# Attention values with V as the stationary operand in column halves, normalised after the product by spread reciprocal sums

## What was changed

The units come in pairs, the two groups `g` of one head number `p`. The product now has 64 columns of V stationary and the turned probabilities streaming (128 columns); head `g` writes partitions 64g to 64g+63 of the accumulator, so the result has features on partitions at once. Per job, TensorE spreads the reciprocal sums (times gate) over 64 partitions each by eight products of a broadcast column with the identity, ScalarE copies them out, and VectorE multiplies. The compressed branch is a product of its own per query tile, added by VectorE. The transposes and identity products at the end are gone. Turned probabilities have four buffers where they had two; the score bank follows `g`.

```diff
@@ -62,11 +62,7 @@
 NSLOT = 3
 NW = 4
 NWS = 8
-FINALS = [(3, "d"), (0, "d"), (2, "d"), (1, "d"), (2, "n"), (0, "n"), (1, "n"), (3, "n")]
-FINAL_AT = [27, 29, 43, 45, 77, 79, 83, 90]
-FINAL_SPLIT = 6
 Y_ODD = (4, 5, 6, 7, 0, 1, 2, 3)
-FINAL_SUM = 96
 MISC = 60
 
 
@@ -155,8 +151,8 @@
             den_ok num_ok pv_mm vw_ok cn_mm isc_r isc_mm t1_mm t1_ev sel_mm sel_ev tm_mm tms_mm
             bt_ev pct_ev bt_mm bs_mm qb_ok ix_r ixc_mm dsb_in dsb_mm cmp_ev cmpt_mm cmpt_ev ixs_ev
             pn_ok dsd_ev pb_mm pb_ev pt_mm pt_ev kc_ok pc_mm vf_mm vf_ev pc_n pct_mm q_sc q_mm kv_out
-            q_te q_t q_of q_o of_mm y_mm std_ok yv_in ys_ok yr_ok yn_ok yg_ok gb_in act_step std_in stats_ok cen_v y_hi nx_ok sg_e ws_ok
-            smp_v smp_a hd_fin smp_y gate_e isc_used sc_ok pe_ok pc_x pc_e q_e dve_step w_lo conv_ok q_g
+            q_te q_t q_r q_o of_mm y_mm std_ok yv_in ys_ok yr_ok yn_ok yg_ok gb_in act_step std_in stats_ok cen_v y_hi nx_ok sg_e ws_ok
+            smp_v smp_a hd_fin smp_y gate_e isc_used sc_ok pe_ok pc_x pc_e q_e dve_step w_lo conv_ok q_g r_ok
             sq_mu""".split()
         sm = {n: sem(n) for n in names}
         gat = [sem(f"gathered{i}") for i in range(5)]
@@ -301,7 +297,7 @@
         CACHE_SLOT = slot_of(c)
         pair_tiles(0, ("qn0", "qn1", "qn2", "qn3"), "w_lo_p")
         c = len(chunks) - 1
-        chunks[c] = (chunks[c][0], ("q_of", len(FINALS)))
+        chunks[c] = (chunks[c][0], ("q_g", 4 * QT))
         SCRATCH_SLOT = slot_of(c)
 
         def out_rows(slot, c0):
@@ -596,9 +592,9 @@
         tmpc = att[:, 3072:3584]
         Pb = [att[:, 3072 + 512 * i:3584 + 512 * i] for i in range(4)]
         PTb = [att[:, 5120 + 512 * i:5632 + 512 * i] for i in range(2)]
-        otok = {("s", n): tm[:, :, P * SLOTS.index(x):P * SLOTS.index(x) + P] for n, x in enumerate(("kc", "vc"))}
-        otok.update({("w", n): tm[:, :, P * SLOTS.index(x):P * SLOTS.index(x) + P] for n, x in enumerate(("ks", "kd"))})
-        otok.update({("d", n): ymix[:, n, 0:S].rearrange("x (p c) -> x p c", p=NP) for n in range(2)})
+        PTb_d = [ymix[:, i, 0:S] for i in range(2)]
+        PTb_n = [att[:, 512 * i:512 * i + 512] for i in range(2)]
+        part = flat[:, BEHIND:BEHIND + 512]
         cache = {"c": cbuf[:, :].rearrange("p (t x) -> p t x", t=NT),
                  "x": ring[:, KEYS_SLOT, :].rearrange("p (t x) -> p t x", t=NT),
                  "y": ring[:, CACHE_SLOT, :].rearrange("p (t x) -> p t x", t=NT)}
@@ -611,8 +607,8 @@
 
         units = []
         jobs = []
-        turns = [0, 1] * NH
-        last_turns = [0, 1, 0, 0, 1, 0, 0, 1, 0, 0, 1, 0, 1, 1, 1, 1]
+        turns = [0, 0, 1, 1] * NP
+        last_turns = [0, 0, 1, 1, 0, 0, 0, 0, 1, 1, 0, 0, 1, 1, 1, 1]
         for branches, pairs in ((("d",), ((3, 0), (2, 1))), (("s", "w"), ((2, 0), (1, 3)))):
             for pair in pairs:
                 for br in branches:
@@ -623,25 +619,41 @@
                         units.append((i, p, g, br, max(0, i - 2) if br == "w" else 0, len(jobs) + n))
                     jobs += [(i, br) for i in pair]
         EARLY, APART, TOKENS_D = len(units) - 26, 3, len(units) - 5
-        assert len(FINALS) == 2 * QT
         first_of = {}
         last_of = {}
         for u, x in enumerate(units):
             first_of.setdefault(x[5], u)
             last_of[x[5]] = u
 
-        def otok_of(o):
-
-            return otok[jobs[o][1], o % 2]
-
-        def final_jobs(f):
-
-            i, kind = FINALS[f]
-            return [o for o, (n, br) in enumerate(jobs) if n == i and (br == "d") == (kind == "d")]
-
-        def final_bank(f):
-
-            return ps[7] if f == len(FINALS) - 1 else ps[4]
+        def turned_home(u):
+
+            if u % 4 < 2:
+                return PTb[u % 2]
+            return PTb_d[u % 2] if units[u][3] == "d" else PTb_n[u % 2]
+
+        def acc(o):
+
+            return ps[5 + o % 2]
+
+        ends = {}
+        for o, (i, br) in enumerate(jobs):
+            ends[last_of[o] + 4] = ("sums", o)
+        for o, (i, br) in enumerate(jobs):
+            if br == "s":
+                assert last_of[o] + 8 not in ends
+                ends[last_of[o] + 8] = ("compressed", o)
+        END_AT = sorted(ends)
+        end_no = {ends[t]: n for n, t in enumerate(END_AT)}
+
+        def by_pair(x):
+
+            return x[:, :].rearrange("x (p q) -> x p q", p=NP)
+
+        def of_job(o):
+
+            i, br = jobs[o]
+            k = NP if br == "d" else 0
+            return ymix[:, k:k + NP, P * i:P * i + P]
 
         cm = mixc
         ytm = flat[:, 0:4 * D].rearrange("p (i d) -> p i d", i=QT)
@@ -1090,8 +1102,6 @@
                                 pe.wait_ge(sm["free_a"], g - 1)
                                 pe.wait_ge(sm["free_b"], g - 1)
                                 split_pass((g, g + 1), (0,), hi, lo, ready, ks=ks)
-                                if n_ln == 2:
-                                    final_added(2 * QT - 1)
                             continue
                         if i >= 4:
                             pe.wait_ge(sm["free_b" if half else "free_a"], g + i - 3)
@@ -1364,8 +1374,6 @@
                         pe.wait_ge(sm["bt_ev"], n0 + st)
                     else:
                         pe.wait_ge(sm["pct_ev"], 1)
-                    if st == 0 and n0:
-                        pe.wait_ge(sm["q_of"], 2 if n0 == 4 else 4)
                     for b in range(2):
                         for t in range(2):
                             last = tr(ps[4][0:key_rows, 256 * b + P * t:256 * b + P * t + P], src_of(2 * (2 * st + b) + t), P)
@@ -1495,7 +1503,13 @@
                     pe.wait_ge(sm["kz_ok"], 2)
                 if u == first_of[4]:
                     pe.wait_ge(sm["kz_ok"], 6)
-                mm(ps[u % 2][:, 0:P * (i + 1 - k0)], big[:, L[f"q{'d' if br == 'd' else 'n'}{p}"], P * i:P * i + P],
+                if u - 2 in ends:
+                    kind, x = ends[u - 2]
+                    if kind == "sums":
+                        pe.wait_ge(sm["q_r"], x + 1)
+                    else:
+                        pe.wait_ge(sm["q_g"], end_no[kind, x] + 1)
+                mm(ps[g][:, 0:P * (i + 1 - k0)], big[:, L[f"q{'d' if br == 'd' else 'n'}{p}"], P * i:P * i + P],
                    KZ["k" + br][:, g, P * k0:P * (i + 1)]).then_inc(sm["q_mm"], 1)
 
             def unit_turned(u):
@@ -1507,58 +1521,40 @@
                     last = tr(ps[2 + u % 2][:, P * b:P * b + P], Pb[u % 4][:, P * b:P * b + P], P)
                 last.then_inc(sm["q_t"], 1)
 
-            def unit_values(u):
-                i, p, g, br, k0, o = units[u]
+            def pair_values(u):
+
+                i, p, _, br, k0, o = units[u]
                 if u == first_of[o] and o >= 2:
-                    pe.wait_ge(sm["q_g"], o - 1)
-                pe.wait_ge(sm["q_te"], u + 1)
-                c = P * p + HD * g
+                    pe.wait_ge(sm["q_g"], end_no["sums", o - 2] + 1)
+                pe.wait_ge(sm["q_te"], u + 2)
                 for b in range(i + 1 - k0):
-                    v = tm[:, k0 + b, P * VS[br] + HD * g:P * VS[br] + HD * g + HD]
-                    last = mm(ps[5 + o % 2][:, c:c + HD], PTb[u % 2][:, P * b:P * b + P], v,
-                              start=(b == 0), stop=(b == i - k0))
-                last.then_inc(sm["q_o"], 1)
-
-            def final_begun(f):
-
-                i, kind = FINALS[f]
-                for p in range(NP):
-                    mm(final_bank(f)[:, P * p:P * p + P], VCb[:, p, :], PcT[:, P * i:P * i + P], start=(p == 0))
-
-            def final_added(f):
-
-                o = final_jobs(f)[-1]
-                pe.wait_ge(sm["q_g"], o + 1)
-                for p in range(NP):
-                    last = mm(final_bank(f)[:, P * p:P * p + P], otok_of(o)[:, p, :], ident[:, :], start=False)
+                    for g in range(2):
+                        r = slice(HD * g, HD * g + HD)
+                        v = tm[:, k0 + b, P * VS[br] + HD * g:P * VS[br] + HD * g + HD]
+                        last = mm(acc(o)[r, P * p:P * p + P], v, turned_home(u + g)[:, P * b:P * b + P],
+                                  start=(p == 0 and b == 0), stop=(b == i - k0))
+                        if b == i - k0:
+                            last.then_inc(sm["q_o"], 1)
+
+            def end_of(t):
+
+                kind, o = ends[t]
+                pe.wait_ge(sm["q_sc"], min(t + 1, len(units)))
+                if t > len(units):
+                    pe.wait_ge(sm["q_r"], o)
+                if kind == "sums":
+                    pe.wait_ge(sm["r_ok"], o + 1)
+                    for p in range(NP):
+                        for g in range(2):
+                            last = mm(ps[1][HD * g:HD * g + HD, P * p:P * p + P],
+                                      rrec[o % 2][:, 2 * p + g:2 * p + g + 1].to_broadcast([P, HD]), ident[:, :])
+                else:
+                    pe.wait_ge(sm["vf_ev"], 1)
```

(120 more changed lines are left out.)

## The program it belongs to

```python
def masked_softmax(s, mask):
    ...
    return e / jnp.maximum(jnp.sum(e, axis=-1, keepdims=True), 1e-30)
...
    o_c = jnp.einsum('btgrj,bjgd->btgrd', p_c.astype(vc.dtype), vc)
...
    o_s = jnp.einsum('btgrnp,btgnpd->btgrd', p_s.astype(sel.dtype), sel[..., 1, :])
...
    o_w = jnp.einsum('btgrl,blgd->btgrd', p_w.astype(kw.dtype), kw[:, :, 1])
    o_n = (gates[..., 0:1] * o_c + gates[..., 1:2] * o_s + gates[..., 2:3] * o_w).astype(qn.dtype).reshape(bn, tq, -1)
...
    o_d = jnp.einsum('btgrk,btkgd->btgrd', p_d.astype(sel_d.dtype), sel_d[:, :, :, 1]).reshape(bn, tq, -1)
    return jnp.concatenate([o_n, o_d.astype(qn.dtype)], axis=-1)
```

## The kernel as it stood

| what | value |
|---|---|
| time, median of 3 runs | 1464.41 us (1463.18 to 1472.62) |
| the profiled execution's own time | 1471.16 us |
| its span | 1469.3 us |
| mean granted TensorE clock | 0.989 |
| TensorE matmul busy | 1413.2 us (96%) |
| TensorE weight load busy | 1336.6 us (91%) |
| VectorE busy | 751.3 us (51%) |
| ScalarE busy | 501.1 us (34%) |
| GpSimd busy | 404.6 us (28%) |

### Profiler output for the unedited kernel

The page is one execution under the profiler, slowest core; times in us unless marked ns, Lnnn a source line. Parts: engine busy times, 40 slices in busy tenths (PEclk is TensorE's granted clock), DMA queues, the critical chain, the costliest instruction groups (busy, mean ns, idle before and its releaser), DMA issues. The chain is left out here.

```text
span 1469.3 us, 27103 instructions
## 1 busy us (share of the span) xinstructions
PE 1413.2 (96%) x11095; PEld 1336.6 (91%) x11095; DVE 751.3 (51%) x1378; ACT 501.1 (34%) x992; POOL 404.6 (28%) x478
## 2 busy tenths in 40 slices
PE   6999998999999999999899989999999999999996
PEld 5999975899999999999799867888999999999996
DVE  3425767577334343345689755434485343343435
ACT  3322124355213132133532445665454033130311
POOL 3014523464011020027735471022663010010102
PEclk9999999999999999999999989999999999999998
DMA  4343070031313213122421153202133132231301
GB/s 151 119 112 115 30 230 6 3 115 58 116 60 114 103 70 115 58 65 63 125 37 38 51 178 105 59 1 58 61 112 116 58 115 100 74 115 58 115 30 59
DMA packets 87195, 123.84 MB, mean 84 GB/s; under 512 B 24438, under 2 KB 42302, under 8 KB 87040
## 3 DMA queue, kind: packets, MB, share of 16 engines
q1 hardware_dynamic: 82048, 107.00, 22.7%
q0 software_dynamic: 5024, 15.10, 3.4%
HBM read 115.62 MB, written 8.57 MB: 85 GB/s over the span
## 5 line engine op out<-in xcount | busy, mean ns | idle before, releaser
L1034 PE MATMUL ps<-xh,ring_lo 128*128 128x260 f32 (+2 forms) x2496 | 505.2, 284 | 1.4 <-ACT big L1609 1.4
L1034 PEld LDWEIGHTS ps<-xh,ring_lo 128*128 128x128 f32 (+2 forms) x2496 | 384.0, 187 | 3.3 <-ACT big L1609 2.3
L1034 PE MATMUL ps<-xh,wr 128*128 128x260 f32 x1568 | 354.3, 285 | 6.5 <-POOL ring_lo L780 2.8
L1034 PE MATMUL ps<-xl,wr 128*128 128x260 f32 x1568 | 351.8, 283 | 6.1 <-DVE xl L2070 3.9
L1034 PEld LDWEIGHTS ps<-xh,wr 128*128 128x128 f32 x1568 | 256.7, 188 | 9.3 <-issue 5.0
L1034 PEld LDWEIGHTS ps<-xl,wr 128*128 128x128 f32 x1568 | 255.8, 188 | 8.2 <-DVE xl L2070 5.1
L833 POOL TENSOR_TENSOR att<-att 128x520 f32<-128x520 f32 (+1 forms) x80 | 77.3, 967 | 548.6 <-DVE att L1996 521.5
L1972 DVE TENSOR_TENSOR ring_lo<-ring,wr 128x1024 fp32r<-128x1024 f32 (+1 forms) x144 | 191.9, 1336 | 64.4 <-ACT wr L1609 64.2
L1034 PE MATMUL ps<-hh,wr 128*128 128x260 f32 x1024 | 222.1, 283 | 0.0
L1034 PE MATMUL ps<-hh,ring_lo 128*128 128x260 f32 x1024 | 221.8, 283 | 0.0
L1034 PE MATMUL ps<-hl,wr 128*128 128x260 f32 x1024 | 221.7, 283 | 0.0
(11 more groups left out here) (354 smaller groups left out, 1727.3 us busy)
## 6 DMA issues: line engine op xcount, KB each, us to landing
ring<-in_w_up SPq DMA_DIRECT2D x16, 2048.0 KB, 8.1
ring<-in_w_down SPq DMA_DIRECT2D x16, 2048.0 KB, 7.9
ring<-in_w_in_e SPq DMA_DIRECT2D x9, 1024.0 KB, 5.5
ring<-in_w_in_e SPq DMA_DIRECT2D x2, 2048.0 KB, 8.7
ring<-in_w_out_e SPq DMA_DIRECT2D x2, 2048.0 KB, 9.7
ring<-in_w_in_o SPq DMA_DIRECT2D x16, 256.0 KB, 5.0
ring<-in_cache_kv POOLq DMA_DIRECT2D x32, 128.0 KB, 2.4
ring<-in_w_out_o SPq DMA_DIRECT2D x8, 512.0 KB, 8.3
```

The costliest lines, as they stand in the source:

```text
L1034: last = pe.matmul(bank(g, half)[0:width(g), 0:H2], w[:, k, :], x[:, k, cols(half)], start=first, stop=final)
```

## A guess before measuring

The prediction took TensorE to bound the kernel where the change acts. With overlap: 1464 - 20 (TensorE's work) + 10 (new waits) + 4 (ScalarE's added work and pairs of short units) = 1458 us, range 1444 to 1489.

## Timing with the edit

The kernel now needs 1.4% more time.

| | time, median (us) | runs | range | granted clock, mean |
|---|---|---|---|---|
| before | 1467.68 | 4 | 1463.18 to 1472.62 | 0.989 (profiled execution) |
| after | 1490.9 | 4 | 1479.95 to 1493.09 | 0.978 (profiled execution; 0.988 in the fastest) |

The change made the kernel slower: ratio 1.0143, 95% interval 1.0078 to 1.0207. The prediction was 1458 us, range 1444 to 1489.

What follows compares the result with a forecast made beforehand.

Steps and rivals of the forecast that it cites:

- TensorE bounds this stage, and the two column halves can overlap: Attention, 829 to 1032 us: TensorE busy all 40 us; neighbouring V matmuls might overlap, at best 26 us, given 55%.
- The overlap and the removed transposes save 20 us net on TensorE: TensorE in attention: V product 26 us less, spreading 11 more, transposes and two-record matmuls 5 less; without overlap 16 more.
- The new waits cost 8 to 12 us: TensorE's order at job ends: twelve waits for ScalarE's copy, four for VectorE's addition, half to one us each.
- The clock: Middle stretches of the attention: TensorE taken to be at full clock; the sum had no term for a change.
- Pairs of long and short units eat some of the gain: Attention: pairs of short units and ScalarE, 7 us busier, take back some gain; 4 us in the sum.
- The other side: Attention: halves do not overlap, spreading matmuls and waits come on top, 1488 us; slower by over 1% given 0.33.

## Afterwards

### Why the prediction was wrong

The main cause of the measured outcome is the waits that the new end of a job puts into TensorE's order of work, together with the lower clock that came with them. (At the end of a job, that is of eight heads of one branch and query tile, TensorE spreads the reciprocal sums over the partitions, ScalarE copies them out of PSUM, VectorE multiplies by them, and TensorE's next scores wait for that copy, as they use the same PSUM bank.) With ScalarE's copy of the spread sums and every wait for it taken out, the kernel took 1465.8 us in place of 1490.9. With the same copy only moved ahead of another one, it took 1473.2 us. The records of the product with V had come to follow each other faster, as intended, but what that gave was less than what the ends of the jobs took.

Point by point:

- *TensorE bounds this stage, and the two column halves can overlap: the overlap is right.* V records (an fp32 matmul is two) start 0.047 us apart on average in a row of sixteen against 0.112 before; in single records of the trace the two halves of a pair start 7 ns apart, and the next pair 109 ns after. With the halves run one after the other, records of one half were 0.109 us apart. The Trainium skill, page "TensorE: Matmul & The Clock Gate", section "The mechanism", says that each tile of the array can hold weights of its own and that tiles overlap, with starts about 4 ns apart; the 7 ns here agree in kind. But TensorE no longer bounded the changed kernel all the time: in a stretch of 40 us where it had been busy throughout, it stood idle for 3 us.
- *The overlap and the removed transposes save 20 us net on TensorE: about right as work, not as time.* By these distances it is 464 x (0.112-0.047) = 30 us less for V, 192 x 0.051 = 10 more for the spreading, and the estimated 5 less for the transposes: 25 us. In the trace, the units away from the ends of jobs gained only 15.4 us, where their share of the V product (180 of its 232 matmuls) would give 23. That the units' chain through VectorE and ScalarE takes the rest is likely, but only argued. Without the copy and its waits the kernel was 7 us faster than the one before at nearly the same clock (1464.5 us at 0.987 against about 1471.5 at 0.988), and the four other new waits were worth 5 us at 0.988. If the two add up, an estimate of what the change gives without any new wait is 12 us, not 20.
- *The new waits cost 8 to 12 us: this step failed.* By single executions at nearly the same clock they cost 20 us (1480.0 to 1464.5 us for the copy and its waits, 1480.0 to 1475.0 for the four others), and more with the clock: by medians the kernel was 25 us faster without the copy and its waits, and 8 us faster without the four ends that add the compressed branch, the latter not clear of noise. The five places of the trace with ends of jobs lose 40.5 us against the kernel before; of that the spreading products are 10 at most, and only 3 us, within noise, by the run with one product of eight. The prediction also counted twelve waits of scores for the copy, where the code has ten: the last two ends come behind the last scores. Their number was too high, so it is the price of each that was too low. The prediction priced a wait as part of the copy and of one other copy before it, 0.5 to 1 us. In the trace that other copy waits itself: for transposes that TensorE makes only behind other work, 2.22 us of idle ScalarE at the end looked at; then come the copy of them, the copy of the sums and the scores. VectorE is held as well and must multiply (0.69 us) before it takes up those scores, and the exp and the transposes behind it come late. For the ten waits for the copy that is 1.5 us each at nearly the same clock and 2.5 us each with the clock. That the place in the order counts, and not the work, is shown by the copy moved ahead: same instructions, 18 us less.
- *The clock: missing in the sum.* The prediction read "full clock" as a given. In the kernel after, the granted clock was 0.91, 0.94 and 0.77 in three of the last four stretches of the attention (910 to 1050 us), that is part of their time at 1.2 GHz in place of 2.4 GHz, and 0.978 over the whole, against 0.989 before. TensorE had stood idle for 0.95 to 2.62 us shortly before each of these falls, but waits of 1.05 and 1.27 us near 972 and 979 us were followed by none, and from 1020 to 1033.6 us the clock stayed at its lower level while TensorE was busy throughout. In one execution at 0.988 the changed kernel took 1479.95 us, 7 to 10 us above the kernel before at the same clock; the other 11 us of its median go with the lower clock. Where the waits were taken out or shortened, the stretches from 910 to 990 us were granted 1.00, and the median of the mean clocks was 0.986 in place of 0.980.
- *Pairs of long and short units eat some of the gain (4 us, with ScalarE's added work): not borne out for the pairs.* The kernel before with its units in that order took 1471.7 us against 1469.7, ratio 1.0009 with an interval from 0.9981 to 1.0038.
- *The other side.* The prediction's way to a slower kernel was a missing overlap, with 1488 us. The time came out there, 1490.9, but by another way: the overlap came, and the waits and the clock cost more than it gave. That the two times are so near is luck. The sum also started at 1464 us, and the kernel before measured 1467.7 beside the changed one.

The Trainium skill, page "TensorEngine Tiling (Array Packing)", section "PSUM Bottleneck", warns that packing matmuls speeds up TensorE but not the copies out of PSUM. The runs agree in part: with the V records at less than half their distance, a copy of 0.59 us decided, but by its place in ScalarE's order more than by its length, for ScalarE was busy only 22 to 23 of 40 us. The 25 and 18 us that the two runs without and with an earlier copy gave are larger than the 10 us, at most, of the added spreading products.

What stays open: how much of the fall in clock each single wait caused, as no run kept TensorE busy through the waits; why 4 of the 26 us that the last unit is late come back behind it; and what took the other 8 to 13 us of the 20 to 25 us of TensorE's work that had been saved.

### What to carry to other kernels

Price a new wait in an engine's order of work by the whole chain up to the moment when every engine of the pipeline has work again, not by the instruction that it waits for: here ten waits for a copy of 0.59 us cost about 1.5 us each at nearly the same clock, and 2.5 us with the clock that went with them. Ask of each instruction that stands ahead of the awaited one what it waits for itself. If a result must pass through a bank that the main loop also uses, place its copy ahead of the loop's own copies on the evacuating engine; that one move gave back 18 of 23 us. When TensorE gets less work in a loop that depends on its full clock, count the clock as a possible cost of the new gaps.

### What the runs showed of the hardware

- Records of fp32 matmuls (two a matmul) with 64 columns stationary and 128 streaming: in the two column halves of the array, two records started 7 ns apart and the next two 109 ns behind the first; in one half alone each record started 109 ns behind the one before.
- Matmuls of one half started ahead of ones of the other half that stand before them in the program: with the halves run one after the other, spreading products started at 976.78 and 976.89 us, V products that precede them at 976.84 and 976.95 us.
- The same kernel on one core varied with the clock that was granted: 1479.95 us at 0.988, 1493.09 at 0.978. From 1020 to 1033.6 us of the slower one the clock stayed at its lower level though TensorE was busy for 13.6 of 13.6 us.
